# Second prefix tile's f product chunk by chunk, and chunk 0's products ahead of the second adaLN unit

## Chip, cores and metric

The kernel runs on the eight cores of one Trainium2 chip, with one program for all and different data on each. The metric is the device time of the slowest core, in microseconds.

## What is computed

One inference step of a one-layer trunk. The part that matters here:

```python
ada = cs @ w_ada[l] + b_ada[l]                      # cs = silu(c)
sh1, sc1, gt1, sh2, sc2, gt2 = jnp.split(ada[:, None, :], 6, axis=-1)
h = rmsnorm(x, g_pre_mix[l]) * (1.0 + sc1) + sh1
q, f, i, g, bg, cg, xv = jnp.split(h @ w_in, [...], axis=-1)
logf = jnp.logaddexp(jnp.log(lbh), jnp.log1p(-lbh) + jax.nn.log_sigmoid(z))   # z = f
ka = (1.0 - lbh) * jax.nn.sigmoid(-z)
# recurrence over the tokens, blockwise: b = cumsum(logf)
kd = k * jnp.exp(b_last[:, None] - b)
S_new = jnp.exp(b_last)[..., None] * S + jnp.einsum('blhk,blhv->bhkv', kd, v)
```

The readout, a short convolution, a merge of the branches and a gated MLP with a convolution follow. The model width is 1024, the state has 4 heads of 128 by 128, the prompt 1024 tokens; eight samples have 16 tokens each. All is float32.

## The kernel before

Each core owns 128 prompt tokens, 4 tokens ahead of them and one sample's 16 tokens (148 columns). It has no exchange with other cores: it computes the state that its own tokens start from out of the 896 tokens before them, as 7 prefix tiles of 128 tokens (PRE = 7), tile 0 being the latest. A tile needs two products with w_in, f and i (512 columns each), and from f the log of the forget gate.

The engines run separate programs in order and meet at semaphores. On TensorE (PE) the first stage goes through the model width in eight chunks of 128. For chunk a it takes an adaLN unit of 1 MB (`first_ada(a)`, 16 matmuls into p6), turns the result that DVE copied to `ada_rows` into columns (`first_columns(a)`, into p7), multiplies the own tokens' h of this chunk by the f and i columns of w_in (`own_f_i(a)`) and prefix tile 0 by them (`first_prefix(a)`, three passes of split operands for f and for i, six matmuls of 512 columns). DVE makes scale and shift of the chunk (`first_modulation`), ACT applies them to the own tokens (`own_h`) and writes the scaled weights rounded (`high_part`); DVE writes what the rounding left (`low_part`). `high_prefix(j)` and `low_prefix(j)` split a prefix tile's x in the same way. `lower_bound_rows` makes two rows of constants by one product each, which ACT copies away.

The bias of f and of i (shift times w_in) comes as a column out of `own_f_i`; DVE puts it on a diagonal (`bias_diagonal`), PE spreads it over rows (`bias_rows(0)` for f into p6, `bias_rows(1)` for i into p7) and ACT copies it to `c_rows` (`bias_row`).

Then a loop runs over the 7 tiles. For tile j PE takes the f product (`prefix_product(j, 0)`, 24 matmuls of 512 columns), the i product (`prefix_product(j, 1)`), a sum of log f over later tokens, kept in p7 (`suffix`), and the state (`state`, in p5); `mean_square(j)` gives the mean squares for the rms norm. ACT and DVE turn the f product into z (L872, semaphore z_rows), softplus, k, log f (L898, semaphore logf) and the i product into v rows (L904). ACT's program has `bias_row(0)`, then `rstd_of(1)` (waits for `mean_square(1)`), then the loop, which starts with tile 0's softplus. `suffix(0)` stands behind tile 1's two products; it is followed by tile 2's f product.

After the loop come the other products with streamed weights in the same way, to the end of the program.

PSUM has eight banks: pz (0 to 3) for products, p4 for mean squares, p5, p6, p7. ZF_BANK names the bank of each tile's f product.

Loads go through SP's queue in the order of LOADS, into 7 slots of 1 MB: SP waits until the slot's last user is done, and everything behind it waits too. X_AFTER says behind which load a prefix tile is issued, SECOND_HALF_AFTER the same of a half unit of w_in.

## Time and profile before

| | us |
|---|---|
| three runs | 443.64, 468.49, 514.24 (median 468.49) |
| the profiled execution | 442.64 |
| its span, slowest core (6) | 440.8 |
| spans of the eight cores | 438.6 to 440.8 |
| PE busy | 414.9 (94%) |
| DVE busy | 194.2 (44%) |
| ACT busy | 142.9 (32%) |

The span goes from the core's first to its last instruction. All rows are of core 6, where no other core is named. In rows of the timeline the first number is the start in us from the start of the span, the second the duration; the brackets at the end hold the idle time of the engine ahead of it and what ended it. PE counts two instructions for each float32 product and one for each product of split operands. The ends of matmuls are modelled, so of two pieces that follow one another the difference of their starts is the better measure.

### The profile page before, as it was taken

What the parts mean: (1) busy time and instruction counts of PE and PEld (TensorE: products, weight loads), DVE (VectorE), ACT (ScalarE), POOL (GpSimd) and SP (SyncE); (2) the same over time, 40 slices, a digit from 0 to 9 for tenths busy, and PEclk for the clock granted to TensorE, in tenths of its full rate; (3) what the DMA queues carried; (4) which work ended last, traced back from release to release, by engine and by line L of the source; (5) the groups of instructions that cost most, each with busy time, mean ns of one, the idle gap of its engine ahead of it and who ended that gap; (6) DMA issues with size and microseconds to landing.
All of it is one profiled execution on the core that took longest, in us unless ns stands there. A gap on an engine that the chain in (4) does not pass through costs nothing.

```text
span 440.8 us, 7361 instructions; the slowest of 8 cores (438.6 to 440.8 us)
## 1 busy us (share of the span) xinstructions
PE 414.9 (94%) x3016; PEld 374.8 (85%) x3016; DVE 194.2 (44%) x439; ACT 142.9 (32%) x316; POOL 8.2 (2%) x15
## 2 busy tenths in 40 slices
PE   0699999999999999999999999989999999999992
PEld 0377887866878899999899888959999999999992
DVE  3445476998657725865621423254432422300002
ACT  2245456666343446124532401244010101101111
POOL 1000000000000010000500000000000000000000
...
GB/s 196 314 322 240 326 345 331 204 171 51 257 211 76 1 193 206 254 148 220 225 158 129 192 288 321 339 328 335 345 292 274 239 258 253 263 225 242 65 1 55
DMA packets 15874, 98.00 MB, mean 222 GB/s; under 512 B 2016, under 2 KB 2400, under 8 KB 5600
## 3 DMA queue, kind: packets, MB, share of 16 engines
...
## 4 chain that ended last, share of the span: by engine, by line
PE 86%; DVE 6%; DMA 3%; ACT 2%; issue 1%; SPq 0%; DVEq 0%; ACTq 0%
PE p_products L1400 51%; PE p_products L1328 11%; PE p_products L1258 4%; DMA sb_raw_weights<-w_ada 3%; PE p L1237 2%; PE p_products L1369 2%; PE p L1211 2%; PE p_products L1316 2%; PE p L1316 1%; PE p L1353 1%; PE p L1576 1%; PE p L1516 1%; PE p L1224 1%; PE p L1247 1%; DVE sb_own_logf_steps L990 1%
## 5 line engine op out<-in xcount | busy, mean ns | idle before, releaser
L1400 PE MATMUL p_products<-sb_middle,sb_raw_weights 128*128 128x148 f32 x1216 | 159.1, 291 | 0.0
L1400 PEld LDWEIGHTS p_products<-sb_middle,sb_raw_weights 128*128 128x128 f32 x1216 | 156.3, 191 | 0.4
L1328 PE MATMUL p_products<-sb_weight_halves,sb_h_prefix_halves 128*128 128x512 f32 x288 | 69.0, 396 | 0.0
L1328 PEld LDWEIGHTS p_products<-sb_weight_halves,sb_h_prefix_halves 128*128 128x128 f32 x288 | 53.5, 188 | 14.3 <-issue 3.5
L1400 PE MATMUL p_products<-sb_hidden,sb_raw_weights 128*128 128x148 f32 x352 | 44.9, 289 | 0.0
L1400 PEld LDWEIGHTS p_products<-sb_hidden,sb_raw_weights 128*128 128x128 f32 x352 | 44.5, 190 | 0.0
L1198 DVE TENSOR_TENSOR sb_middle<-sb_middle,sb_rstd 128x592 f32<-128x592 f32 x2 | 1.5, 772 | 47.9 <-ACT sb_middle L648 47.9
L692 ACT ACTIVATE sb_gate_with_history<-p_products 128x296 f32<-128x296 f32 x11 | 4.6, 418 | 50.9 <-PE p_products L1400 47.7
L1169 DVE TENSOR_SCALAR sb_gate_with_history<-sb_gate_with_history,sb_constants 128x8 f32<-128x8 f32 x11 | 2.5, 231 | 41.3 <-ACT sb_gate_with_history L692 41.3
L1258 PE MATMUL p_products<-sb_middle,sb_raw_weights 128*128 128x149 f32 x128 | 20.2, 316 | 0.0
L1258 PEld LDWEIGHTS p_products<-sb_middle,sb_raw_weights 128*128 128x128 f32 x128 | 18.6, 208 | 0.1
L1400 PEld LDWEIGHTS p_products<-sb_merged,sb_raw_weights 128*128 128x128 f32 x128 | 16.3, 190 | 1.0 <-DVE sb_merged L1158 1.0
L1400 PE MATMUL p_products<-sb_merged,sb_raw_weights 128*128 128x148 f32 x128 | 16.9, 290 | 0.1
L522 ACT ACTIVATE sb_gate_softplus<-p_products 128x296 f32<-128x296 f32 x12 | 5.0, 415 | 35.0 <-PE p_products L1400 35.0
L522 ACT ACTIVATE sb_logf_steps<-sb_logf_steps 128x512 f32<-128x512 f32 x14 | 8.8, 632 | 20.9 <-DVE sb_logf_steps L872 16.7
L701 ACT ACTIVATE sb_ffn_squares<-p_products 128x296 f32<-128x296 f32 x4 | 1.7, 418 | 41.6 <-PE p_products L1400 41.6
L1177 DVE SCALAR_TENSOR_TENSOR sb_gate_conv<-sb_gate_with_history,sb_param_cols,sb_gate_conv 128x148 f32<-128x148 f32 x44 | 14.4, 370 | 0.8
L1127 DVE SCALAR_TENSOR_TENSOR sb_branch_gates<-p_products,sb_gate_softplus 128x296 f32<-128x296 f32 x8 | 3.7, 465 | 23.4 <-ACT sb_gate_softplus L524 23.4
L452 ACT ACTIVATE sb_middle<-sb_middle,sb_modulations 128x16 f32<-128x16 f32 (+1 forms) x16 | 6.3, 441 | 22.1 <-DVE sb_modulations L768 22.1
L749 DVE TENSOR_TENSOR sb_squares<-sb_squares 128x512 f32<-128x512 f32 (+5 forms) x24 | 11.7, 486 | 3.4 <-ACT sb_squares L424 2.8
L1237 PE MATMUL p<-sb_raw_weights,sb_silu_c 128*32 128x256 f32 x128 | 10.3, 447 | 2.9 <-DMA sb_raw_weights<-w_ada 2.9
L695 ACT ACTIVATE sb_gate_conv<-sb_gate_conv 128x296 f32<-128x296 f32 x11 | 4.9, 450 | 23.1 <-DVE sb_gate_conv L1177 23.1
(256 smaller groups left out, 510.2 us busy)
## 6 DMA issues: line engine op xcount, KB each, us to landing
...
```

Source lines behind the costliest of these rows:

```text
L452: last = act.activation(M[:, a, tokens], M[:, a, tokens], ACT.Identity, scale=scale1[:, a, c:c + 1], bias=shift1[:, a, c:c + 1])
L522: link(act.activation(t, z, ACT.Abs))
L695: act.activation(Y[:, i % 2], Y[:, i % 2], ACT.Silu).then_inc(sem("gate_silu"), 1)
L749: last = dve.tensor_tensor(sq[:, 0:half, 0:n], sq[:, 0:half, 0:n], sq[:, half:2 * half, 0:n], ALU.add)
L1177: last = dve.scalar_tensor_tensor(y[:, a], u, ffn_w[:, w, f:f + 1], y[:, a], ALU.mult, ALU.add)
L1211: last = pe.matmul(p6[COND * j:COND * (j + 1), :], silu_c[:, k, :], raw[:, n % RAW_SLOTS, j * 512:(j + 1) * 512], start=(k == 0), stop=(k ...
L1237: last = pe.matmul(p6[COND * j:COND * (j + 1), 0:2 * P], silu_c[:, k, :], raw[:, n % RAW_SLOTS, k * 2 * P:(k + 1) * 2 * P], start=(step == ...
L1258: last = pe.matmul(pz[:, m // 3, m % 3 * (T + 1):(m % 3 + 1) * (T + 1)], unit(a // 2)[:, at:at + P], M_bias[:, a, :], start=opens, stop=op ...
L1316: last = pe.matmul(bank, hp[:, 0, a, k, :], halves[:, k // 2, b, at:at + HW], start=(q == 0 and k == 0), stop=(q == 2 and k == KD - 1))
L1328: last = pe.matmul(zi(j) if part else zf(j), hp[:, j % 2, a, k, :], halves[:, k // 2, b, at:at + HW], start=(q == 0 and k == 0), stop=(q = ...
L1369: last = pe.matmul(pz[:, n % 4, i * T:(i + 1) * T], unit(PRODUCTS[n][0])[:, at:at + P], M[:, k, :], start=opens, stop=opens, skip_group_ch ...
L1400: last = pe.matmul(pz[:, bank, i * T:(i + 1) * T], unit(m)[:, at:at + P], moving[:, k0 + k, :], start=start, stop=stop, skip_group_check=n ...
```

## The change

Tile 1's f product no longer stands in the loop. It is taken chunk by chunk (`second_prefix(k)`, three matmuls), chunks 0 to 3 behind `first_prefix(3)` to `first_prefix(6)`, and chunks 4 to 7 behind `bias_rows(0)`. It collects in p7, so the chunks' columns move from p7 into the last four columns of p4, and both bias rows go through p6, one after the other. `suffix(0)`, which writes p7, waits for tile 1's z. Prefix tile 1 is loaded behind adaLN unit 3, not 5; its split is done in the first stage. `lower_bound_rows` and `own_f_i(0)` stand ahead of `first_ada(1)` on PE, and `first_prefix(0)` right behind it. `mean_square(0)` and `mean_square(1)`, with DVE's sums and ACT's squares for them, come later.

```diff
--- before.py
+++ after.py
@@ -106,11 +106,11 @@
     LOADS += [("main", _m)] + [("ada", _a) for _n, _product in enumerate(PRODUCTS) if _product[0] == _m
                                for _a in ADA_LATE.get(_n, ())]
 
-X_AFTER = {("ada", 1): 0, ("ada", 5): 1, ("ada", KD): 3, ("ada", KD + 2): 4, ("ada", KD + 4): 5, ("ada", KD + 6): 6}
+X_AFTER = {("ada", 1): 0, ("ada", 3): 1, ("ada", KD): 3, ("ada", KD + 2): 4, ("ada", KD + 4): 5, ("ada", KD + 6): 6}
 LOAD_OF = {unit: n for n, unit in enumerate(LOADS)}
 
 SECOND_HALF_AFTER = {("ada", 1): 1, ("ada", 3): 3, ("ada", 5): 5, ("main", 3): 7}
-ZF_BANK = (3, 0, 3, 0, 3, 0, 3)
+ZF_BANK = (3, None, 3, 0, 3, 0, 3)
 ZI_BANK = (None, 1, 2, 1, 2, 1, 2)
 
 
@@ -256,6 +256,7 @@
 
         pz = top.enter_context(nc.psum_tensor("p_products", [P, 4, 512], F32))
         p4, p5, p6, p7 = (top.enter_context(nc.psum_tensor(f"p_{n}", [P, 512], F32)) for n in range(4, 8))
+        columns_of_chunk = p4[:, 508:512]
 
         def pair(n):
 
@@ -303,7 +304,7 @@
                                      f32(fi_chunk(halves[:, c // 2, 0], c)), ALU.mult, ALU.subtract).then_inc(sem("w_lo"), 1)
 
         def zf(j):
-            return pz[:, ZF_BANK[j], :]
+            return p7[:, :] if j == 1 else pz[:, ZF_BANK[j], :]
 
         def zi(j):
             return pz[:, ZI_BANK[j], :] if j else p5[:, :]
@@ -465,29 +466,29 @@
                 act.wait_ge(sem("norm"), 1)
                 own_h(0)
                 high_part(act, 0)
-                own_h(1)
-                high_prefix(0)
                 act.wait_ge(sem("lb_mm"), 1)
                 act.activation(row_log_1mlb, pz[:, ZF_BANK[0], :], ACT.Copy).then_inc(sem("lb_rows"), 1)
                 act.wait_ge(sem("lb_mm"), 2)
                 act.activation(row_log_lb, p5[:, :], ACT.Copy).then_inc(sem("lb_rows"), 1)
+                high_prefix(0)
+                own_h(1)
                 high_part(act, 1)
                 own_h(2)
                 high_part(act, 2)
                 own_h(3)
                 high_part(act, 3)
+                high_prefix(1)
                 squares(1)
                 own_h(4)
                 high_part(act, 4)
                 own_h(5)
                 high_part(act, 5)
-                rstd_of(0)
                 own_h(6)
                 high_part(act, 6)
-                squares(2)
                 own_h(7)
                 high_part(act, 7)
-                high_prefix(1)
+                rstd_of(0)
+                squares(2)
 
                 def bias_columns():
 
@@ -513,7 +514,7 @@
 
                 def bias_row(part):
                     act.wait_ge(sem("c_mm"), part + 1)
-                    act.activation(c_rows[:, part], (p6, p7)[part][:, :], ACT.Copy).then_inc(sem("c_rows"), 1)
+                    act.activation(c_rows[:, part], p6[:, :], ACT.Copy).then_inc(sem("c_rows"), 1)
 
                 bias_row(0)
                 rstd_of(1)
@@ -762,8 +763,8 @@
 
                     dve.wait_ge(sem("chunk_T"), a + 1)
                     b_scale, b_shift = (b_ada[:, section, a:a + 1] for section in ADA_SECTIONS[0:2])
-                    link(dve.tensor_scalar(scale1[:, a], p7[:, 0:2], b_scale, 1.0, ALU.add, ALU.add))
-                    dve.tensor_scalar(shift1[:, a], p7[:, 2:4], b_shift, None, ALU.add).then_inc(sem("chunk_read"), 1)
+                    link(dve.tensor_scalar(scale1[:, a], columns_of_chunk[:, 0:2], b_scale, 1.0, ALU.add, ALU.add))
+                    dve.tensor_scalar(shift1[:, a], columns_of_chunk[:, 2:4], b_shift, None, ALU.add).then_inc(sem("chunk_read"), 1)
                     dve.wait_ge(sem("chunk_read"), a + 1)
                     dve.tensor_scalar(scale1[:, a], scale1[:, a], cols[:, COL["g_pre_mix"]][:, a:a + 1], None, ALU.mult) \
                         .then_inc(sem("mods"), 1)
@@ -824,10 +825,10 @@
                     .then_inc(sem("norm"), 1)
                 first_rows(0)
                 first_modulation(0)
+                low_part(dve, 0)
+                low_prefix(0)
                 first_rows(1)
                 first_modulation(1)
-                low_part(dve, 0)
-                low_prefix(0)
                 first_rows(2)
                 low_part(dve, 1)
                 first_modulation(2)
@@ -837,6 +838,7 @@
                 first_rows(4)
                 low_part(dve, 3)
                 first_modulation(4)
+                low_prefix(1)
                 sum_of_squares(1)
                 first_rows(5)
                 low_part(dve, 4)
@@ -847,11 +849,10 @@
                 first_rows(7)
                 low_part(dve, 6)
                 first_modulation(7)
-                sum_of_squares(2)
                 low_part(dve, 7)
                 bias_diagonal(0)
-                low_prefix(1)
                 bias_diagonal(1)
+                sum_of_squares(2)
 
                 def kd_of(j):
                     dve.wait_ge(sem("suffix_exp"), j + 1)
@@ -1206,7 +1207,7 @@
                     pe.wait_ge(sem(f"raw_in{n % RAW_SLOTS}"), 16 * landings(n))
                     if a == KD:
                         pe.wait_ge(sem("chunk_rows"), KD)
-                        pe.wait_ge(sem("c_rows"), 1)
+                        pe.wait_ge(sem("c_rows"), 2)
                     for j in range(4):
                         last = pe.matmul(p6[COND * j:COND * (j + 1), :], silu_c[:, k, :],
                                          raw[:, n % RAW_SLOTS, j * 512:(j + 1) * 512], start=(k == 0), stop=(k == KD - 1))
@@ -1244,7 +1245,7 @@
                     if a:
                         pe.wait_ge(sem("chunk_read"), a)
                     for half in range(2):
-                        last = pe.matmul(p7[:, 2 * half:2 * half + 2], ada_rows[:, half * P:(half + 1) * P], group_rows,
+                        last = pe.matmul(columns_of_chunk[:, 2 * half:2 * half + 2], ada_rows[:, half * P:(half + 1) * P], group_rows,
                                          start=True, stop=True)
                     last.then_inc(sem("chunk_T"), 1)
 
@@ -1296,7 +1297,9 @@
                 def bias_rows(part):
 
                     pe.wait_ge(sem("c_diagonal"), part + 1)
-                    pe.matmul((p6, p7)[part][:, :], ones, kd_rows[:, part], start=True, stop=True).then_inc(sem("c_mm"), 1)
+                    if part:
+                        pe.wait_ge(sem("c_rows"), 1)
+                    pe.matmul(p6[:, :], ones, kd_rows[:, part], start=True, stop=True).then_inc(sem("c_mm"), 1)
 
                 def lower_bound_rows():
 
@@ -1318,6 +1321,17 @@
                         if k == KD - 1:
                             last.then_inc(sem(done), 1)
 
+                def second_prefix(k):
+
+                    pe.wait_ge(sem("hp_lo"), 2)
+                    pe.wait_ge(sem("w_lo"), k + 1)
+                    at = k % 2 * 2 * HW
+                    for q, (a, b) in enumerate(PASSES):
+                        last = pe.matmul(zf(1), hp[:, 1, a, k, :], halves[:, k // 2, b, at:at + HW],
+                                         start=(q == 0 and k == 0), stop=(q == 2 and k == KD - 1))
+                    if k == KD - 1:
+                        last.then_inc(sem("zf_mm"), 1)
+
                 def prefix_product(j, part):
 
                     for q, (a, b) in enumerate(PASSES):
@@ -1335,7 +1349,7 @@
                     pe.wait_ge(sem("logf"), j + 1)
                     if j == 0:
                         pe.wait_ge(sem("triangles"), 2)
-                        pe.wait_ge(sem("c_rows"), 2)
+                        pe.wait_ge(sem("z_rows"), 2)
                     else:
                         pe.wait_ge(sem("suffix_exp"), j)
                         for half in range(2):
@@ -1407,12 +1421,12 @@
                 own_mean_square()
                 first_ada(0)
                 first_columns(0)
+                lower_bound_rows()
+                own_f_i(0)
                 first_ada(1)
+                first_prefix(0)
                 first_columns(1)
-                own_f_i(0)
-                lower_bound_rows()
                 first_ada(2)
-                first_prefix(0)
                 first_columns(2)
                 own_f_i(1)
                 first_ada(3)
@@ -1425,33 +1439,39 @@
                 own_f_i(3)
                 first_ada(5)
                 first_prefix(3)
+                second_prefix(0)
                 first_columns(5)
                 own_f_i(4)
-                mean_square(0)
                 first_ada(6)
                 first_prefix(4)
+                second_prefix(1)
                 first_columns(6)
                 own_f_i(5)
                 first_ada(7)
                 first_prefix(5)
+                second_prefix(2)
                 first_columns(7)
                 own_f_i(6)
+                pe.wait_ge(sem("chunk_read"), KD)
+                mean_square(0)
                 first_prefix(6)
+                second_prefix(3)
                 own_f_i(7)
-                mean_square(1)
                 first_prefix(7)
                 bias_rows(0)
+                for k in range(4, KD):
+                    second_prefix(k)
+                mean_square(1)
 
                 pending = list(range(KD, 2 * KD))
                 for j in range(PRE):
                     if j == 2:
                         suffix(0)
-                    if j >= 1:
+                    if j >= 2:
                         pe.wait_ge(sem("hp_hi"), j + 1)
-                        if j == 1:
+                        if j == 3:
                             pe.wait_ge(sem("bank0"), 1)
-                        else:
-                            pe.wait_ge(sem("z_rows"), j - 1)
+                        pe.wait_ge(sem("z_rows"), j - 1)
                         prefix_product(j, 0).then_inc(sem("zf_mm"), 1)
                     if j == 1:
                         bias_rows(1)
```

## Rows read from the trace of the kernel before

**Rows 1.** The page's first part: busy time, share of the span, instructions.
```profile
PE 414.9 (94%) x3016; PEld 374.8 (85%) x3016; DVE 194.2 (44%) x439; ACT 142.9 (32%) x316; POOL 8.2 (2%) x15
```

**Rows 2.** Timeline of PE, the start: start, duration, line, operation, shape, idle time before.
```profile
14.95 1.02 PE L1247 MATMUL p<-sb_constants,sb_ada_rows 128*128 128x2 f32 x4 [0.55 <-DVE sb_ada_rows L759]
18.03 1.94 PE L1237 MATMUL p<-sb_raw_weights,sb_silu_c 128*32 128x256 f32 x16 [2.06 <-DMA sb_raw_weights<-w_ada]
...
21.39 4.32 PE L1258 MATMUL p_products<-sb_middle,sb_raw_weights 128*128 128x149 f32 x16
25.50 1.78 PE L1305 MATMUL p_products<-sb_logf_steps,sb_constants 128*128 128x512 f32 x2
```

**Rows 3.** Timeline of PE, one chunk of the first stage and the next unit.
```profile
33.13 1.07 PE L1237 MATMUL p<-sb_raw_weights,sb_silu_c 128*32 128x256 f32 x16
34.13 0.96 PE L1316 MATMUL p_products<-sb_weight_halves,sb_h_prefix_halves 128*128 128x512 f32 x3
...
35.62 0.50 PE L1247 MATMUL p<-sb_constants,sb_ada_rows 128*128 128x2 f32 x4
35.98 2.27 PE L1258 MATMUL p_products<-sb_middle,sb_raw_weights 128*128 128x149 f32 x16
38.19 1.07 PE L1237 MATMUL p<-sb_raw_weights,sb_silu_c 128*32 128x256 f32 x16
```

**Rows 4.** Timeline of PE, from the bias rows to the one wait behind them.
```profile
63.46 1.02 PE L1299 MATMUL p<-sb_kd_rows,sb_constants 128*128 128x512 f32 x2
63.92 6.06 PE L1328 MATMUL p_products<-sb_weight_halves,sb_h_prefix_halves 128*128 128x512 f32 x24
69.81 1.02 PE L1299 MATMUL p<-sb_kd_rows,sb_constants 128*128 128x512 f32 x2
...
76.15 0.63 PE L1345 MATMUL p<-sb_logf_halves,sb_triangles 128*128 128x512 f32 x2
...
90.27 0.38 PE L1294 MATMUL p<-sb_constants,sb_squares 128*128 128x1 f32 x2 [0.53 <-DVE sb_squares L749]
```

**Rows 5.** Timelines of ACT (first three rows) and DVE, tile 0's chain.
```profile
65.02 0.25 ACT L438 ACTIVATE sb_rstd_of_tokens<-p,sb_eps 128x1 f32<-128x1 f32 x1
65.30 0.20 ACT L440 ACTIVATE sb_rstd_of_tokens<-sb_rstd_of_tokens 128x1 f32<-128x1 f32 x1
66.04 0.63 ACT L522 ACTIVATE sb_logf_steps<-sb_logf_steps 128x512 f32<-128x512 f32 x1 [0.53 <-DVE sb_logf_steps L872]
...
65.25 0.75 DVE L872 SCALAR_TENSOR_TENSOR sb_logf_steps<-p_products,sb_rstd_of_tokens,sb_bias_product_rows 128x512 f32<-128x512 f32 x1
74.66 0.69 DVE L898 TENSOR_TENSOR sb_logf_halves<-sb_logf_steps,sb_logf_halves 128x512 fp32r<-128x512 f32 x1
75.93 0.74 DVE L872 SCALAR_TENSOR_TENSOR sb_logf_steps<-p_products,sb_rstd_of_tokens,sb_bias_product_rows 128x512 f32<-128x512 f32 x1
```

**Rows 6.** Timeline of PE, the start, on core 2 (first row) and core 1.
```profile
21.12 3.76 PE L1258 MATMUL p_products<-sb_middle,sb_raw_weights 128*128 128x149 f32 x16
...
25.74 1.92 PE L1305 MATMUL p_products<-sb_logf_steps,sb_constants 128*128 128x512 f32 x2
27.45 1.20 PE L1305 MATMUL p<-sb_logf_steps,sb_constants 128*128 128x512 f32 x2
```

**Rows 7.** Loads of adaLN units 3 and 4: issues, and time to landing.
```profile
L357 SPq DMA_DIRECT2D sb_raw_weights<-w_ada x2: 697/704/711, 6.9 to 8.2; - x2
...
DMA to landing us min/median/max: 23.0/24.2/25.5
```

**Rows 8.** Cores 1, 6: PE's last matmuls, and windows (third number from the end: granted clock).
```profile
431.25 0.77 PE L1576 MATMUL p<-sb_ffn_squares,sb_constants 128*128 128x148 f32 x4 [0.51 <-ACT sb_ffn_squares L701]
434.00:435.00 1.00, 0.00 (x0) 0.00 (x0) 0.96 (x2) 0.00 (x0) 0.00 (x0) 0.50 0.00 0
...
432.40 0.77 PE L1576 MATMUL p<-sb_ffn_squares,sb_constants 128*128 128x148 f32 x4 [0.51 <-ACT sb_ffn_squares L701]
436.50:437.00 0.50, 0.00 (x0) 0.00 (x0) 0.50 (x1) 0.00 (x0) 0.00 (x0) 0.61 0.00 0
```

## The prediction

> **What bounds the kernel now.** I read the page's first part, then TensorE's timeline, then ACT's and DVE's timelines beside it, then transfers and clock. TensorE (PE) is busy for 94% of the span [rows 1], so a change gains only where PE idles or runs at the lower level of its clock, and loses where it makes PE idle.
>
> In the first stage PE idles 2.06 us for the second adaLN unit's load and 0.55 us for a copy of rows, and its matmuls run at half pace: the 16 matmuls of an adaLN unit take 1.94 us there [rows 2] and 1.07 us later [rows 3]. From 28 us to 63 us PE goes through eight chunks with no idle time, 5.06 us from one unit to the next [rows 3]. From 63 us there is one short wait, 0.53 us at 90.27 for a sum of squares on DVE [rows 4]. DVE and ACT are much closer behind than that suggests: tile 0's z starts on DVE at 65.25, its log f ends at 75.35 and tile 1's z at 76.67 [rows 5], while PE takes up `suffix(0)` at 76.15 [rows 4]. That chain is nearly as long as the 12.7 us of PE work between the bias rows at 63.46 and 76.15, so it is a second bound with about 1 us of slack.
>
> **What is gained: the start.** `lower_bound_rows` and `own_f_i(0)` now run between the first unit's columns and the second unit, where PE idles. The columns end at 14.95 + 1.02 = 15.97 [rows 2]. The diagonals that the lower-bound rows need come from DVE work ahead of the first unit's row copy, and ACT's own_h(0) hides under the two row products. At the lower level a row product costs 1.71 us from start to start (core 1, [rows 6]), so two 3.4 us, to 19.4; own_f_i(0) costs 4.11 us [rows 2], to 23.5. Before, the clock rose on this core late in the first row product (1.78 us, against 1.92 at the lower level throughout), about 5.7 us after own_f_i(0) began at 21.39. If it takes as long from 15.97 it rises at 21.7, and own_f_i(0) ends at 22.6; I take that and keep 23.5 as the other end. Then unit 1 (1.0), chunk 0's prefix products (1.5, from 34.13 to 35.62), columns (0.36) and unit 2 (1.0) [rows 3] reach 26.5. A new small wait follows, since unit 2's columns now stand right behind unit 2: 0.55 us for the row copy, as in rows 2. With the columns (0.36) and own_f_i(1) at 2.2 us [rows 3] PE comes to unit 3 at 29.6, or 30.5 at the other end.
>
> Unit 3 is issued at 6.91 and lands 23.0 us later, at 29.9; unit 4 at 8.15 + 25.5 = 33.65 [rows 7]. Unit 3 was used at 33.13 [rows 3], so the gain is 3.2 us, bounded by the load, or 2.6. SP now issues prefix tile 1 between the two. Unit 4 and the half unit ahead of it (1.5 MB) took 3.75 us, so a 0.5 MB tile costs 1.25 us (an estimate from these two landings) and unit 4 lands at 34.9, where PE arrives at 29.9 + 5.06 = 35.0. Later units wait for a buffer that own_f_i(1) frees, which now comes earlier. I take a gain of 3.0 us.
>
> **What is moved: the f product of tile 1.** It is 24 matmuls, 5.5 us or 0.229 us each: bias rows, which measure 0.86 us, and the 24 together fill 63.46 to 69.81 [rows 4]. The count doesn't change. Twelve go into chunks 3 to 6, ahead of `bias_rows(0)`, twelve behind it. The moved copy and subtraction of tile 1 on ACT and DVE lie beside PE's chunks and I cost them at nothing: without that cover they would be some 1.0 and 1.2 us, once. The shift of columns into p4 and of the second bias row into p6 costs nothing either: `bias_rows(1)` waits for ACT's copy of the first, which has 2.75 us of matmuls to hide in, and would cost 0.6 us without them.
>
> So `bias_rows(0)` starts at 63.46 - 3.0 + 2.75 - 0.1 (`mean_square(1)`, moved behind) = 63.1 and ends at 64.0. Twelve matmuls end at 66.7, `mean_square(1)` at 66.85, `bias_rows(1)` at 67.7, the i product of tile 1 (5.5) at 73.2. There PE takes up `suffix(0)`, which took 12.7 us before and takes 10.1 now, since half the cover has gone ahead of the bias rows.
>
> **What is added: two waits.** The first is on ACT. In its program rstd_of(1) stands ahead of tile 0's softplus and needs `mean_square(1)`, which used to be done at 62 and now comes at 66.85. From rstd_of(1)'s start to its end ACT needs 65.30 + 0.20 - 65.02 = 0.48 us, so the softplus starts at 67.35, not 66.04 [rows 5]: 1.3 us late. Queued behind it is the whole chain of tile 0 on ACT and DVE. DVE's own share, with sum_of_squares(2) now ahead of z, would be ready sooner (z at about 65.1).
>
> The second is on PE. Tile 1's f product now sits in p7, which `suffix(0)` overwrites, so `suffix(0)` waits for z_rows 2, that is for tile 1's z, and not just for log f of tile 0. That z ended at 76.67; 1.3 us later is 78.0 [rows 5], and `suffix(0)` starts at 78.05. PE arrives at 73.2: it idles 4.85 us. Everything of tile 2 stands behind it in PE's order. The length doesn't depend on the gain at the start, as PE and the chain both count from the bias rows. The net shift is 78.05 - 76.15 = 1.9 us later, in spite of the 3.0 us gained.
>
> **The clock after the stall.** The rows show what such an idle stretch does. At the end of the program, the granted clock fell from 1.00 to 0.50, from 2.4 to 1.2 GHz, within 2.0 us of core 1's last matmul (432.02 to 434.0) and 3.4 us of core 6's (433.17 to 436.6) [rows 8]; the other six cores lie between. A stall of 4.85 us is longer than all eight. In the first stage matmuls sped up some 3.2 us after dense work began on core 2 (its own_f_i(0) took 3.76 us; 4.32 is the time at the lower level throughout, so x + (4.32 - x) / 2 = 3.76 gives x = 3.2) and some 6.0 us after on core 1, whose dense work began at 21.63 (25.74 - 4.11) and whose second row product at 27.45 is the first that is faster, 1.20 against 1.92 us [rows 6]. At half pace that is 1.6 to 3.0 us lost; I take the middle, 2.3. On the same point the Trainium skill (TensorE: Matmul & The Clock Gate, section HAM oscillation — how this bites in real kernels) says that a wait between groups of matmuls puts the clock back, so that the next group starts cold; by that the sum is the one with the 2.3, and without it the 444.0 of the second case below. The fall at the end of this trace agrees; no row of before shows a fall in the middle.
>
> **The sum.** PE reached the sum of squares at 90.27 - 0.53 = 89.74 [rows 4]. It now does so at 89.74 + 1.9 + 2.3 = 93.94. DVE, 1.3 us later than before, is done at about 91.6, so the 0.53 us wait is gone: 93.94 - 90.27 = 3.7 us later. Behind that PE is the bound again, and the shift goes through to the end. The profiled execution took 442.64 us (span 440.8): 442.64 + 3.7 = 446.3. That execution lies 1.0 us under the lowest of the three timed runs, 443.64, and far under their median, 468.49; runs that spread from 443.64 to 514.24 aren't explained by work in the trace, and I forecast on the profiled execution's scale.
>
> **The rivals.**
> - The stall comes but the clock holds: suffix at 78.05, the sum of squares at 89.74 + 1.9 = 91.64, so +1.4 us: 444.0. For it: no stall in mid-program is to be seen. Against: all eight falls at the end took less than 4.85 us.
> - The other side, faster: tile 0's chain hides. Then PE's work is unchanged and the 3.0 us and the old 0.53 us are gained: about 439.2. It needs z of tile 1 by 73.2, 4.85 us before my sum; it breaks even where that z is ready 1.4 us earlier than summed and the clock holds. For it: before, the chain kept up with PE. Against: its instructions on ACT and DVE follow one another, so they can't be compressed, and rstd_of(1) alone delays it.
> - The loads set the pace, and the start gains little: with x tile 1 ahead, units 3 and 4 land later than summed. Every microsecond that isn't gained is added: with a gain of 0.5 us the time is 446.3 + 2.5 = 448.8. For it: unit 3's load is already where I have it ending the wait. Against: unit 4 had 4.5 us to spare before (33.65 against 38.19 [rows 3, 7]).
>
> **How the numbers follow.** My forecast has 0.55, with bounds of its own: gain 3.2 and 1.6 lost to the clock give 445.4, gain 2.6 and 3.0 lost 447.4. The clock holding has 0.15, the chain hiding 0.13, the slow loads 0.12, and 0.05 is left for what I haven't seen. The predicted time is 446.3. The range takes in the second case and most of the last, down to 442.0 for partial hiding and up to 449.5: about 0.8. About 2%, or 8.9 us, is what a measurement of this kernel can tell from no change; none of the four cases reaches 451.5 or 433.8. Slower by over 2% has 0.05, faster 0.03, within it 0.92.
>
> **What would show it.** In the profile after: adaLN unit 3 starting on PE near 30 (the gain at the start); the bias rows near 63.1 on this core; ACT's rstd_of(1) waiting for `mean_square(1)`; PE idle of 4 to 5 us ahead of `suffix(0)`, released by DVE's z line; a granted clock of 0.50 there, and the 24 matmuls behind it slower than 5.5 us; no wait at `mean_square(3)`. The forecast is wrong if that idle time is short, or if PE isn't about 3 us ahead at unit 3.

## The result, and the profile after

The changed kernel is slower: its ratio to the kernel before is 1.0177, with an interval of 1.0159 to 1.0195. Its profiled execution took 452.18 us (spans of the eight cores 446.3 to 450.4), against 442.64. With 3.7 us forecast and 7.9 measured by the ratio (0.0177 x 443.6), the time lies above the forecast's range, which ended at 449.5. Run again beside the experiments (e7), the same kernel gave 1.0133 (1.0111 to 1.0154).

Lines of the page of after (slowest core, 1), which answer to [rows 1]: busy time; granted clock and DMA share, both in tenths, in 40 slices of 11 us each.

```profile
PE 416.6 (92%) x3016; PEld 374.7 (83%) x3016; DVE 194.1 (43%) x439; ACT 142.6 (32%) x316; POOL 8.7 (2%) x15
...
PEclk9998899799999999999999999999999999999998
DMA  7999999305347015745653579999998888777201
```

PE's busy time grew by 1.7 us only; its share fell from 94% to 92%. So the time went into waiting. In the clock's row, the two 8s stand at 34 to 56 us and the 7 at 79 to 90 us. The waits of PE on that core, by line (total us, times, longest):

```profile
PE p L1238 <- DMA sb_raw_weights<-w_ada: 6.4, 4, 2.7
PE p L1359 <- DVE sb_logf_steps L873: 4.8, 1, 4.8
```

Two waits, then: 6.4 us for adaLN units (two short waits and two long ones), and 4.8 us for DVE's z, once. Only the second was forecast. Core 1's timeline of PE shows both (columns as in [rows 2]):

```profile
31.93 1.07 PE L1238 MATMUL p<-sb_raw_weights,sb_silu_c 128*32 128x256 f32 x16 [2.72 <-DMA sb_raw_weights<-w_ada]
32.93 1.65 PE L1319 MATMUL p_products<-sb_weight_halves,sb_h_prefix_halves 128*128 128x512 f32 x3
...
46.33 1.75 PE L1238 MATMUL p<-sb_raw_weights,sb_silu_c 128*32 128x256 f32 x16 [2.23 <-DMA sb_raw_weights<-w_ada]
48.01 1.65 PE L1319 MATMUL p_products<-sb_weight_halves,sb_h_prefix_halves 128*128 128x512 f32 x3
...
70.75 1.13 PE L1302 MATMUL p<-sb_kd_rows,sb_constants 128*128 128x512 f32 x2
71.31 3.33 PE L1330 MATMUL p<-sb_weight_halves,sb_h_prefix_halves 128*128 128x512 f32 x12
74.48 0.28 PE L1295 MATMUL p<-sb_constants,sb_squares 128*128 128x1 f32 x2
74.61 1.10 PE L1302 MATMUL p<-sb_kd_rows,sb_constants 128*128 128x512 f32 x2
75.16 6.03 PE L1342 MATMUL p_products<-sb_weight_halves,sb_h_prefix_halves 128*128 128x512 f32 x24
85.95 1.19 PE L1359 MATMUL p<-sb_logf_halves,sb_triangles 128*128 128x512 f32 x2 [4.77 <-DVE sb_logf_steps L873]
86.94 7.51 PE L1342 MATMUL p_products<-sb_weight_halves,sb_h_prefix_halves 128*128 128x512 f32 x24
94.30 0.28 PE L1295 MATMUL p<-sb_constants,sb_squares 128*128 128x1 f32 x2
...
101.81 0.28 PE L1295 MATMUL p<-sb_constants,sb_squares 128*128 128x1 f32 x2
```

Ahead of unit 3, at 31.93, and of unit 5, at 46.33, PE waits for the load; the f product of prefix tile 0 behind it takes 1.65 us both times, and unit 5 itself 1.75 us, where [rows 3] had 0.96 and 1.07. The bias rows come at 70.75. From there the forecast can be read line by line: twelve matmuls, `mean_square(1)`, the second bias row, the i product, a wait of 4.77 us, `suffix(0)` at 85.95, and 24 matmuls in 94.30 - 86.94 = 7.36 us in place of 5.5. No wait is left at `mean_square(3)` (101.81), where [rows 4] had 0.53 us.

Windows of the same core (busy time of PE, PEld, DVE, ACT and POOL, then granted clock, DMA share, GB/s):

```profile
30.00:32.00 2.00, 0.07 (x4) 0.07 (x8) 0.00 (x0) 2.00 (x5) 0.00 (x0) 1.00 0.97 330
32.00:34.00 2.00, 2.00 (x19) 1.22 (x20) 0.93 (x2) 0.12 (x1) 0.00 (x0) 0.73 0.99 367
34.00:36.00 2.00, 2.00 (x8) 1.61 (x6) 0.69 (x1) 0.00 (x0) 0.00 (x0) 0.50 1.09 367
...
85.00:90.00 5.00, 4.05 (x10) 3.21 (x11) 4.90 (x9) 2.38 (x4) 0.00 (x0) 0.50 0.32 111
```

On this core the clock falls to half level behind each long wait; the rows show it behind the load of unit 3 (0.73, then 0.50) and behind the stall (0.50 from 85 to 90). The wait that starts the chain late is on ACT (first two rows), and the z that ends PE's wait is the last row:

```profile
74.79 0.26 ACT L439 ACTIVATE sb_rstd_of_tokens<-p,sb_eps 128x1 f32<-128x1 f32 x1 [2.28 <-PE p L1295]
...
75.19 0.61 ACT L523 ACTIVATE sb_logf_steps<-sb_logf_steps 128x512 f32<-128x512 f32 x1
...
85.06 0.74 DVE L873 SCALAR_TENSOR_TENSOR sb_logf_steps<-p,sb_rstd_of_tokens,sb_bias_product_rows 128x512 f32<-128x512 f32 x1
```

rstd_of(1) waited 2.28 us for `mean_square(1)` at 74.48; tile 0's softplus follows it at 75.19, and tile 1's z starts at 85.06, 0.89 us ahead of `suffix(0)`.

To see what each part is worth over all cores, I cut each kernel's span at two marks on PE: the start of `bias_rows(0)`, and the start of the first streamed product behind the loop. All numbers are means of eight cores in one profiled execution, in us; the ratios come from the timed runs. e9 to e12 ran on another chip than e1 to e8.

| kernel | to the bias rows | from there to the streamed products | from there to the end | ratio to before (95% interval) |
|---|---|---|---|---|
| before | 62.40 | 86.81 | 290.13 | 1 |
| changed | 68.21 | 90.91 | 288.70 | 1.0177 (1.0159 to 1.0195) |
| e7 changed, run again | 66.14 | 90.92 | 288.68 | 1.0133 (1.0111 to 1.0154) |
| e1 start order alone | 62.01 | 86.82 | 289.76 | 0.9988 (0.9973 to 1.0003) |
| e3 early load alone | 62.97 | 86.81 | 290.19 | 0.9998 (0.9988 to 1.0007) |
| e2 change without the start order | 65.26 | 90.86 | 288.72 | 1.0133 (1.0110 to 1.0157) |
| e6 change, load late | 64.13 | 90.89 | 288.68 | 1.0096 (1.0067 to 1.0125) |
| e9 change, units held | 66.66 | 91.00 | 288.64 | 1.0142 (1.0116 to 1.0168) |
| e11 start order, 0.5 MB less | 61.12 | 86.80 | 289.37 | 0.9969 (0.9952 to 0.9985) |
| e12 change, 1 MB less | 61.99 | 90.61 | 288.80 | 1.0044 (1.0022 to 1.0065) |
| e4 change, rstd later | 65.72 | 88.72 | 288.78 | 1.0121 (1.0085 to 1.0157) |
| e5 change, stall filled | 65.98 | 88.64 | 288.96 | 1.0124 (1.0101 to 1.0146) |
| e8 change, stall covered (cores 0 to 5) | 66.17 | 88.20 | 288.71 | none |
| e10 all of it undone | 65.59 | 86.16 | 289.92 | 1.0039 (1.0024 to 1.0053) |

Against before, the changed kernel is 5.8 us later at the bias rows, loses 4.1 us more up to the streamed products, and gets 1.4 us back behind them. Of the 5.8 us, 2.65 are matmuls moved ahead of the bias rows (2.75 less `mean_square(1)`); 3.2 are lost in place of the 3.0 that were to be gained. On the mean of its eight cores unit 3 still starts 1.1 us earlier than in before (30.95 against 32.05); then PE waits 0.9 us for unit 4 and 2.3 us for unit 5, and the clock falls five times on four of the cores, which costs some 1.6 us each (core 1: 6.69 us from unit 3 to unit 4 without the wait, against 5.06 in [rows 3]), 1.0 us on the mean. e8 has no ratio, and its row holds cores 0 to 5 alone, because two cores were disturbed in five of its six timed runs, the profiled one (cores 6 and 7) among them; the sixth took 447.96 us. The first column scatters: in the five executions whose first stage is that of the changed kernel it lies between 65.67 and 68.21 (66.3 in the mean; all eight cores of e8 taken), and from core to core by some 4 us. As the slowest core sets the time, that scatter costs too. In part it is the pace of the loads: in the first 44 us a core moved 12.3 MB on the mean in the changed kernel and 12.8 MB in e7 (the sizes of the transfers in the traces), with the DMA engines busy from 8 us on in both. Of before, by contrast, the eight spans lay within 2.2 us.

### The profile page after: what moved, and what is told of

It reads as the page before. It is cut to its first block, busy times and chain, and to the rows that moved or that the text cites. A ratio compares the mean times of both kernels' runs of the same rounds, so it can differ in the third digit from the quotient of the medians.

```text
span 450.4 us, 7369 instructions; the slowest of 8 cores (446.3 to 450.4 us)
## 1 busy us (share of the span) xinstructions
PE 416.6 (92%) x3016; PEld 374.7 (83%) x3016; DVE 194.1 (43%) x439; ACT 142.6 (32%) x316; POOL 8.7 (2%) x15
## 4 chain that ended last, share of the span: by engine, by line
PE 82%; DMA 7%; DVE 5%; ACT 3%; SPq 1%; issue 1%; DVEq 0%; ACTq 0%
PE p_products L1414 50%; PE p_products L1342 13%; DMA sb_raw_weights<-w_ada 4%; DMA sb_x_prefix<-x_prefix 4%; PE p_products L1259 2%; PE p_products L1383 2%; PE p L1212 2%; PE p L1367 1%; PE p_products L1319 1%; PE p L1330 1%; PE p L1596 1%; PE p L1319 1%; PE p L1536 1%; PE p L1225 1%; PE p L1359 1%; PE p L1238 1%
## 5 line engine op out<-in xcount | busy, mean ns | idle before, releaser
L1414 PE MATMUL p_products<-sb_middle,sb_raw_weights 128*128 128x148 f32 x1216 | 157.4, 289 | 0.0
L1414 PEld LDWEIGHTS p_products<-sb_middle,sb_raw_weights 128*128 128x128 f32 x1216 | 154.6, 189 | 0.4
L1342 PE MATMUL p_products<-sb_weight_halves,sb_h_prefix_halves 128*128 128x512 f32 x264 | 64.8, 403 | 0.0
L1342 PEld LDWEIGHTS p_products<-sb_weight_halves,sb_h_prefix_halves 128*128 128x128 f32 x264 | 50.5, 194 | 13.5 <-issue 3.0
L1259 PE MATMUL p_products<-sb_middle,sb_raw_weights 128*128 128x149 f32 x128 | 18.0, 294 | 0.0
L1259 PEld LDWEIGHTS p_products<-sb_middle,sb_raw_weights 128*128 128x128 f32 x128 | 16.9, 191 | 0.9 <-ACT sb_middle L457 0.5
L303 DVE SCALAR_TENSOR_TENSOR sb_weight_halves<-sb_raw_weights,sb_modulations,sb_weight_halves 128x1024 fp32r<-128x1024 f32 x8 | 10.2, 1280 | 6.2 <-ACT sb_weight_halves L296 6.2
```

The lines of the kernel that those rows point to most:

```text
L303: dve.scalar_tensor_tensor(fi_chunk(halves[:, c // 2, 1], c), fi_chunk(unit(c // 2), c), scale1[:, c, 0:1], f32(fi_chunk(halves[:, c // 2, ...
L1259: last = pe.matmul(pz[:, m // 3, m % 3 * (T + 1):(m % 3 + 1) * (T + 1)], unit(a // 2)[:, at:at + P], M_bias[:, a, :], start=opens, stop=op ...
L1342: last = pe.matmul(zi(j) if part else zf(j), hp[:, j % 2, a, k, :], halves[:, k // 2, b, at:at + HW], start=(q == 0 and k == 0), stop=(q = ...
L1414: last = pe.matmul(pz[:, bank, i * T:(i + 1) * T], unit(m)[:, at:at + P], moving[:, k0 + k, :], start=start, stop=stop, skip_group_check=n ...
```

## The experiments

### The start alone, and the early load alone (e1, e3)

e1 is the kernel before with the diff's first part only: on PE, and with the order that ACT and DVE need for it.

```diff
                 first_ada(0)
                 first_columns(0)
+                lower_bound_rows()
+                own_f_i(0)
                 first_ada(1)
+                first_prefix(0)
                 first_columns(1)
-                own_f_i(0)
-                lower_bound_rows()
                 first_ada(2)
-                first_prefix(0)
```

> The kernel before with only the new order of the start (lower-bound rows and own_f_i(0) ahead of adaLN unit 1, chunk 0's prefix products right behind it); prefix tile 1 is loaded behind unit 5 as before, its f product stays in the loop. Theory 1 (the early load of prefix tile 1 holds the adaLN units up, the new order alone is good): units 3, 4 and 5 land as before, PE reaches unit 3 near 30 and keeps some 2 to 3 us of it to the bias rows, which start near 60.5 to 61.5 on core 6; ratio to before 0.993 to 0.996. Theory 2 (loads set the pace in any order, and a PE that comes earlier only waits for them): PE waits 2 us and more for units 3 to 5, the clock falls there, the bias rows start at 63 or later; ratio 0.999 to 1.006.

Measured: 0.9988 (0.9973 to 1.0003), bias rows at 62.01, so 0.4 us gained and not 3.0, between the two cases expected. PE does come to unit 3 early, and waits there 0.9 to 2.6 us. Unit 3 still starts 1.7 us earlier than in before on the mean; most of that goes again, in waits of 0.4 to 1.6 us at unit 6 on five cores and by the clock, which falls behind the wait at unit 3 on three. The loads give the pace, even with prefix tile 1 where it was.

e3 is the kernel before with one entry of X_AFTER moved, ("ada", 5): 1 to ("ada", 3): 1.

> The kernel before with one thing changed: prefix tile 1 is issued behind adaLN unit 3 and no longer behind unit 5. Theory 1: unit 4 lands 2 to 3 us later (36 to 37 on core 6, was 33.65) and unit 5 at 42 to 44 (was 40.5); PE, which uses unit 5 at 43.25, waits 0 to 1.5 us; ratio 1.000 to 1.004. Theory 2 (the place of that tile doesn't matter): units 4 and 5 land at most 1.3 us later, no wait on PE; ratio 0.999 to 1.001.

Measured: 0.9998 (0.9988 to 1.0007), bias rows 0.6 us later, no wait at unit 2 or any later one. An early load costs nothing as long as PE isn't early as well: the old start left it the slack.

### The change without the start order (e2)

PE, ACT and DVE take the start in the order of before again; all else is the changed kernel.

```diff
                 first_columns(0)
-                lower_bound_rows()
-                own_f_i(0)
                 first_ada(1)
-                first_prefix(0)
                 first_columns(1)
+                own_f_i(0)
+                lower_bound_rows()
                 first_ada(2)
+                first_prefix(0)
```

> The changed kernel with the start in the order of before: what is left is tile 1's f product taken in chunks 3 to 7 and the early load of prefix tile 1. Both theories: PE idles 4.8 us ahead of suffix(0) and the clock falls, as the length of that wait doesn't depend on the start; from the bias rows to the mean square of tile 3 some 31 us, against 26.8 before. Theory 1: with no gain at the start PE comes to units 4 and 5 some 3 us later than in the changed kernel, so it waits under 1.5 us for them in sum; bias rows 2.7 to 4 us later than before (2.75 us of that the moved matmuls); ratio 1.014 to 1.019, about that of the changed kernel. Theory 2 gives the same here: 1.014 to 1.019. Were the time clearly under 1.012, the stall would be cheaper than I have it.

Measured: a ratio of 1.0133, just under the 1.014 to 1.019 expected; bias rows at 65.26, 2.86 us behind before, which is the 2.75 us of tile 1's twelve matmuls moved ahead of them, with little wait for loads (1.07 us at unit 5 on one core, at most 0.25 elsewhere); 90.86 us behind that. So the second column's loss of 4.1 us belongs to tile 1's f product and what was moved for it (the early load leaves that column as it was, by e3), and the start order gave the whole change nothing to set against it.

### The load of prefix tile 1 behind unit 5 again, and units 6 and 7 held back (e6, e9)

e6 is the changed kernel with the old entry of X_AFTER; tile 1's split on ACT and DVE and `second_prefix(0)` come one chunk later, as the data does.

```diff
-X_AFTER = {("ada", 1): 0, ("ada", 3): 1, ...
+X_AFTER = {("ada", 1): 0, ("ada", 5): 1, ...
...
                 first_prefix(3)
-                second_prefix(0)
...
                 first_prefix(4)
+                second_prefix(0)
                 second_prefix(1)
```

> The changed kernel with prefix tile 1 loaded behind adaLN unit 5 again, as before the change; its split comes one chunk later on ACT and DVE, and chunk 0's matmuls of its product one chunk later on PE. Theory 1 (that load, ahead of units 4 and 5, makes PE wait): the waits for units 4 and 5 (3 us in sum in the changed kernel) go, bias rows 2.5 to 4 us earlier than in the changed kernel, ratio 0.006 to 0.009 under it. Theory 2 (loads set the pace in any order): the wait moves to unit 6, as in the run of the new start alone; bias rows less than 1.5 us earlier, ratio within 0.003 of the changed kernel's.

Beside it, the changed kernel once more:

> The changed kernel itself, unaltered, so that the runs beside it have a reference on their own chip. Its stretch from the bias rows to the mean square of tile 3 should again take 31 us (wait of 4.77 us on every core, clock down behind it). The first stage should vary, as it hangs on loads: bias rows 3 to 6 us later than before. Ratio to before 1.013 to 1.019.

Measured: e7 has its waits at units 3, 4 and 5 (up to 2.35 us each) and the 4.77 us on all eight cores. In e6 the waits at units 4 and 5 are gone but for 0.3 us, a wait of 0.6 to 1.9 us at unit 6 is new on seven cores, and the bias rows come at 64.13, 2.0 us ahead of e7. With e10's 65.59, which has the same first stage, the two late-load executions give 64.9 in the mean against 66.3: some 1.5 us. That lies between the two cases expected and nearer to the second, which also had the wait move to unit 6. 0.5 MB at the 305 GB/s of this stretch is 1.7 us.

But why does unit 5 land so late? On core 6 of after it landed at 44.3 us (its issue and its time to landing), where PE at the forecast's pace wanted it at 35.0 + 5.06 = 40.1. Either later loads, issued at 29 to 31 us, share the DMA engines with it, or the bytes issued ahead of it just take that long. e9 holds two of the later loads back, and with them what stands behind them in SP's queue:

```diff
+                    if kind == "ada" and u in (6, 7):
+                        hold("own_chunk", u - 3)
```

> The changed kernel, with one thing more: SP holds the load of adaLN unit 6 until own_f_i(2) is done and that of unit 7 until own_f_i(3) is done, so that some 2 MB which were issued at about 29 to 31 us no longer stand beside unit 5's load on the 16 engines; what is issued ahead of unit 5 is unaltered. Theory 1 (later loads share the engines with unit 5 and slow it): the wait of PE at adaLN unit 5, 0.2 to 2.2 us on the cores of the changed kernel run again, falls under 0.5 us on every core, unit 5 starts at 39 to 41 and not at 41 to 44.5, the bias rows come at about 64.5 in place of 66.1 (mean of the cores), ratio to the kernel before about 1.010. Theory 2 (only the bytes issued ahead of unit 5 count): waits at units 4 and 5 as in the changed kernel, bias rows at 66 or later, ratio 1.013 or above. Under either, a wait at unit 6 or 7 can be new; if it takes up what unit 5 gains, the holding is no cure, and the start of unit 5 alone decides between the two.

Measured: no cure. Bias rows at 66.66, ratio 1.0142 (1.0116 to 1.0168), as in the second case expected. Timeline of PE, core 6, units 3, 4 and 5:

```profile
30.02 1.07 PE L1240 MATMUL p<-sb_raw_weights,sb_silu_c 128*32 128x256 f32 x16 [1.90 <-DMA sb_raw_weights<-w_ada]
...
36.76 1.07 PE L1240 MATMUL p<-sb_raw_weights,sb_silu_c 128*32 128x256 f32 x16 [1.61 <-DMA sb_raw_weights<-w_ada]
...
44.29 1.07 PE L1240 MATMUL p<-sb_raw_weights,sb_silu_c 128*32 128x256 f32 x16 [2.41 <-DMA sb_raw_weights<-w_ada]
```

Unit 5 still starts at 42 to 45 us, behind waits of up to 2.8 us. So units 6 and 7 are not what makes it late, as far as they were held: unit 6 is issued at 36.0 us on the mean in place of 29 to 30, which is still 7 us ahead of unit 5's landing. But it isn't shown either that only what is issued ahead counts. e3 has the same loads ahead of unit 5. There unit 5 lands at 40.4 us on the mean, when a core has moved 11.4 MB; in e7 it lands at 42.8 us and after 12.4 MB, in e9 at 43.4 us and after 12.1 MB. So where PE comes early and the loads are issued early, 0.7 to 1.0 MB from behind unit 5 goes ahead of its landing. Whether that delays it stays open.

### Fewer bytes (e11, e12)

If bytes are the cause, taking bytes away must bring the forecast's gain back. e12 is the changed kernel without the loads of prefix tiles 0 and 1 (e11: e1 without that of tile 0); POOL fills their places.

```diff
                 def x_tile(j):
+                    if j in (0, 1):
+                        return
...
+                for j in (0, 1):
+                    pool.memset(xp[:, j], 0.5).then_inc(sem(f"x_in{j}"), 16)
```

> The changed kernel, but prefix tiles 0 and 1 aren't loaded: POOL fills their place with a constant (the result is then another, and only the time is read). So 1 MB less stands ahead of units 4 and 5 on the DMA engines, 3.4 us at 305 GB/s; every other instruction is the same. Theory 1 (the failed step of the forecast is the loads): PE goes without waits from unit 3 on, at 28 or so, a chunk every 5.06 us and from unit 5 on 5.74, and reaches the bias rows at 60.5 to 62.5, against 66.1 in the changed kernel and about 62.0 in the forecast (both bias rows and what follows then as in the changed kernel: 15.2 us from the bias rows to suffix(0), 4.77 us of it waiting, and 31.0 us to mean_square(3)); ratio 1.003 to 1.006, which is the forecast's 446.3 against 442.64. Theory 2 (something else in the new order, on PE, ACT or DVE, takes those 4 us): bias rows at 65 or later, ratio 1.011 or above.

> The kernel before with the new start order alone (whose ratio was 0.9988 and whose bias rows came at 62.0, mean of the cores), but prefix tile 0 isn't loaded: POOL fills its place with a constant at about 8 us (the result is then another, and only the time is read). So 0.5 MB less stands ahead of adaLN units 2 to 6 on the DMA engines; PE, ACT and DVE have the same instructions. Theory 1 (the gain of 3.0 us that was forecast from the new order of the start is there on PE, and the loads hold it back): 0.5 MB at the 305 GB/s of that stretch is 1.7 us, so the waits of PE at units 3 and 6 (0.9 to 2.6 and 0 to 1.6 us) go to near nothing, unit 3 starts at 28 to 28.5, the bias rows come at 60 to 60.7, ratio 0.994 to 0.996. Theory 2 (PE or the chain of DVE and ACT holds the start back, and the loads end just when they are needed): bias rows stay at 61.7 to 62.3, ratio 0.998 to 1.000.

Measured: e12's bias rows come at 61.99 on the mean of the cores. The forecast's arithmetic, 63.46 to 63.1 on core 6, is 0.36 us less than before, so 62.04 on the mean. The ratio is 1.0044 (1.0022 to 1.0065), as expected; the expectation's last half sentence, which equates that with 446.3 against 442.64, is wrong (that is 1.0083), and what makes up the difference stands in the next section. Timeline of PE, core 6, the units 3 to 6, the bias rows and `suffix(0)`:

```profile
27.81 1.07 PE L1242 MATMUL p<-sb_raw_weights,sb_silu_c 128*32 128x256 f32 x16
...
32.88 1.07 PE L1242 MATMUL p<-sb_raw_weights,sb_silu_c 128*32 128x256 f32 x16
...
38.10 1.07 PE L1242 MATMUL p<-sb_raw_weights,sb_silu_c 128*32 128x256 f32 x16
...
43.86 1.07 PE L1242 MATMUL p<-sb_raw_weights,sb_silu_c 128*32 128x256 f32 x16
...
60.96 1.13 PE L1306 MATMUL p<-sb_kd_rows,sb_constants 128*128 128x512 f32 x2
...
76.15 1.19 PE L1363 MATMUL p<-sb_logf_halves,sb_triangles 128*128 128x512 f32 x2 [4.77 <-DVE sb_logf_steps L877]
```

A unit every 5.1 to 5.8 us with no wait (0.7 us at most on the other cores), and then the same stall. On the mean of the cores unit 3 starts at 28.91, 3.1 us ahead of before: the 3.0 us of the forecast. So PE, ACT and DVE keep the forecast's pace once the loads are out of the way; e12 takes away 1 MB, though, where the change put 0.5 MB ahead, so it doesn't say that those 0.5 MB alone are the cause. e11 gained less than expected: bias rows at 61.12, 0.9 us ahead of e1 and not 1.3 to 2, ratio 0.9969 (0.9952 to 0.9985); waits of up to 2.5 us at unit 3 and of 0.4 to 1.4 us at unit 6 remain, so 0.5 MB was not enough there.

### The stall at `suffix(0)` (e4, e5, e8, e10)

e4 moves rstd_of(1) behind tile 0's first softplus on ACT, so that the wait for `mean_square(1)` no longer delays it.

```diff
                 bias_row(0)
-                rstd_of(1)
...
+                    if j == 0:
+                        rstd_of(1)
```

> The changed kernel with ACT's rstd_of(1) moved behind tile 0's first softplus, so that this no longer waits for mean_square(1) on PE. If that wait delays the chain as summed, the softplus starts 1.6 us earlier against the bias rows, PE idles 3.1 us ahead of suffix(0) in place of 4.8, and the time falls by 1.6 us, by more (up to 4 us) on a core whose clock then doesn't fall: ratio to before 1.009 to 1.014. If ACT's wait is hidden behind DVE, PE still idles 4.8 us and the ratio is that of the changed kernel, 1.016 to 1.020.

Measured: the wait falls from 4.77 us to between 3.16 and 3.19, 1.6 us less (core 6):

```profile
80.65 0.70 PE L1360 MATMUL p<-sb_logf_halves,sb_triangles 128*128 128x512 f32 x2 [3.19 <-DVE sb_logf_steps L874]
```

The second column falls by 2.2 us, to 88.72: 1.6 of the wait, the rest by the clock, which is back sooner behind the shorter wait (`suffix(0)` takes 0.54 us and the 24 matmuls 7.08 on core 6, against 0.99 and 7.36 on core 1 of after). The ratio, 1.0121, didn't follow as far as the profile did; its interval is wide.

e5 fills the stall: 18 matmuls that nobody needs, ahead of `suffix(0)`.

```diff
                     if j == 2:
+                        pe.wait_ge(sem("bank0"), 1)
+                        for n in range(18):
+                            pe.matmul(pz[:, 0, :], hp[:, 1, 0, n % KD, :], halves[:, n % SPLIT, 0, 0:HW], start=True, stop=True)
                         suffix(0)
```

> The changed kernel with 18 needless matmuls of 512 columns (some 4.0 us, their results are used by nothing) in the PSUM bank that is free, put right ahead of suffix(0), where PE idles 4.77 us. suffix(0) still starts when tile 1's z is there. If the second half of the loss is the clock that falls in that idle time: it doesn't fall, the stretch from suffix(0) to the mean square of tile 3 shrinks from 15.8 to 13.6 us, and the time falls by 2 to 2.4 us: ratio 0.005 under that of the changed kernel beside it. If the clock isn't what makes the matmuls behind the wait slow: no gain, ratio unchanged.

Measured, timeline of PE and one window on core 6 (the filling is L1471):

```profile
77.63 4.24 PE L1471 MATMUL p_products<-sb_weight_halves,sb_h_prefix_halves 128*128 128x512 f32 x18
82.57 0.70 PE L1359 MATMUL p<-sb_logf_halves,sb_triangles 128*128 128x512 f32 x2 [0.70 <-DVE sb_logf_steps L873]
83.11 5.65 PE L1342 MATMUL p_products<-sb_weight_halves,sb_h_prefix_halves 128*128 128x512 f32 x24
88.60 0.28 PE L1295 MATMUL p<-sb_constants,sb_squares 128*128 128x1 f32 x2
...
85.00:90.00 5.00, 5.00 (x25) 4.15 (x24) 4.49 (x7) 2.33 (x4) 0.00 (x0) 1.00 0.26 93
```

0.70 us of the wait is left, the 24 matmuls behind it take 88.60 - 83.11 = 5.49 us in place of 7.36, and the clock holds at 1.00. `suffix(0)` starts no earlier, since the chain on ACT and DVE is the same: from the bias rows to `mean_square(3)` the eight cores need 28.71 us, against 31.02 in e7. These 2.3 us are the clock's share by itself. The ratio, 1.0124, lies 0.001 under e7's and not the 0.005 expected. On the mean of the eight spans the profiled execution is 2.2 us shorter than e7's (443.6 against 445.7), but the time is that of the slowest core, and there are three runs of each; that the stretch is worth 2.3 us is shown by the profile and not by the time.

e8 takes e4's edit and puts tile 2's f product ahead of `suffix(0)`, as useful filling (tile 2's split of x comes earlier for it).

```diff
                 for j in range(PRE):
-                    if j == 2:
-                        suffix(0)
                     if j >= 2:
...
                         prefix_product(j, 0).then_inc(sem("zf_mm"), 1)
+                    if j == 2:
+                        suffix(0)
```

> The changed kernel with rstd_of(1) behind tile 0's softplus and, beside that, PE taking tile 2's f product ahead of suffix(0) in place of behind it; ACT and DVE split tile 2's x earlier for it. If the order of PE's program is the whole cause of the second half of the loss, PE no longer idles ahead of suffix(0), the clock holds, and from the bias rows to the mean square of tile 3 it takes 25.5 to 27 us (31 in the changed kernel, 26.8 before); what is left over the kernel before is the first stage alone, ratio 1.002 to 1.008. If the chain of ACT and DVE is the bound whatever PE does, a wait of 2 us or more turns up behind suffix(0), and the stretch takes 28 us or more, ratio over 1.009.

Measured: no wait at `suffix(0)` any more, and 26.63 us from the bias rows to `mean_square(3)` against 26.80 in before. But a new wait of 2.65 us stands at `mean_square(3)` for DVE's squares, and on five of the six cores the clock fell behind it, as on core 1:

```profile
78.45 0.63 PE L1364 MATMUL p<-sb_logf_halves,sb_triangles 128*128 128x512 f32 x2
...
89.36 0.58 PE L1300 MATMUL p<-sb_constants,sb_squares 128*128 128x1 f32 x2 [2.64 <-DVE sb_squares L752]
89.88 3.64 PE L1217 MATMUL p<-sb_raw_weights,sb_silu_c 128*32 128x512 f32 x16
```

The 16 matmuls of an adaLN unit take 3.64 us there, against 1.92 in e10's timeline below. So the stall was not removed but moved, to a place where it costs less. The ratio expected, 1.002 to 1.008, stays untested.

e10 takes it all away: e6's late load, e8's order, and `mean_square(3)` behind the adaLN units that followed it, which then run during DVE's squares.

```diff
                     for a in pending[:ADA_AFTER[j]]:
                         ada(a)
                     pending = pending[ADA_AFTER[j]:]
+                    if j == 2:
+                        mean_square(3)
```

> The changed kernel with every cause that the runs so far found taken away at once: prefix tile 1 is loaded behind adaLN unit 5 again (its split and chunk 0's product one chunk later), rstd_of(1) stands behind tile 0's first softplus, tile 2's f product ahead of suffix(0), and mean_square(3) behind the two adaLN units that followed it, which then cover the wait of 2.65 us for tile 3's squares that the kernel with the covered stall showed. Tile 1's f product stays where the change put it, half of it in the first stage. If the account is complete, the terms add: bias rows at 64.1 (as with the late load alone), from there to mean_square(3) 26.6 + 0.2 or so with the two units, 1.92 us, done ahead of it: 88.9 us on the scale on which the kernel before has 89.2 with the units still to come at 89.7. The ratio is then 0.997 to 1.003, no difference to the kernel before. If something else of the change costs time (the shared bank of the bias rows, the columns in p4, work on DVE in another order), the ratio stays at 1.005 or above, and the place is to be seen in the stretch from the bias rows to the product behind mean_square(3). If tile 1's early f product is worth something by itself, the ratio is 0.995 or below.

Measured: 1.0039 (1.0024 to 1.0053), between the first two cases. Timeline of PE, core 6:

```profile
88.98 1.92 PE L1217 MATMUL p<-sb_raw_weights,sb_silu_c 128*32 128x512 f32 x16
91.69 0.38 PE L1300 MATMUL p<-sb_constants,sb_squares 128*128 128x1 f32 x2 [0.79 <-DVE sb_squares L752]
...
98.86 0.73 PE L1361 MATMUL p<-sb_logf_halves,sb_triangles 128*128 128x512 f32 x2 [1.20 <-DVE sb_logf_halves L904]
```

The second column is 86.16 us, 0.65 less than before. With 2.75 us of its work moved ahead of the bias rows it should be 86.81 - 2.75 = 84.06, had that work been on the path. The difference of 2.1 us is in the two waits, 0.79 and 1.20 us, both for DVE. So the moved product buys nothing: behind the bias rows the chain on DVE and ACT is the bound as soon as PE gets 1 us ahead, and PE's matmuls taken earlier only make the bias rows later. Of the versions that load everything none beats the kernel before clearly; e1 is the nearest, with 0.9988.

## Why the prediction was wrong, step by step

- **The gain at the start, 3.0 us: wrong.** This is the step that failed. PE does come early: on core 6 of after it is ready for unit 3 at 28.8 (its start at 31.13 less a wait of 2.35), where the forecast had 29.6 for PE and 29.9 for the load. But "unit 4 lands at 34.9" became 36.6, and "later units wait for a buffer that own_f_i(1) frees, which now comes earlier" took the issue of a load for its landing, so that the waits at units 4 and 5 were put at nothing. Unit 5 on core 6, before and after (issue, then us to landing):

```profile
L357 SPq DMA_DIRECT2D sb_raw_weights<-w_ada x1: 328/328/328, 33.4 to 33.4; - x1
...
DMA to landing us min/median/max: 7.1/7.1/7.1
...
L358 SPq DMA_DIRECT2D sb_raw_weights<-w_ada x1: 327/327/327, 29.0 to 29.0; - x1
...
DMA to landing us min/median/max: 15.3/15.3/15.3
```

It was issued 4.4 us earlier and landed at 44.3, 3.8 us later than before (40.5). With the bias rows of after at 68.21, 5.8 us behind before and not 0.4 ahead, this step alone is 6.2 us off on that execution and 4.3 on the mean of five.
- **What stood against it in the trace of before.** Windows of before, core 6, columns as above; the last two numbers are DMA share and GB/s:

```profile
8.00:20.00 12.00, 5.72 (x38) 2.62 (x38) 5.90 (x16) 3.48 (x8) 0.75 (x2) 1.00 0.99 297
20.00:30.00 10.00, 9.49 (x44) 7.08 (x45) 4.02 (x8) 4.30 (x8) 0.00 (x0) 1.00 1.01 304
30.00:40.00 10.00, 10.00 (x86) 8.01 (x85) 4.74 (x11) 5.22 (x11) 0.00 (x0) 1.00 0.76 265
40.00:50.00 10.00, 10.00 (x87) 8.18 (x86) 5.64 (x14) 4.71 (x13) 0.00 (x0) 1.00 1.01 306
50.00:60.00 10.00, 10.00 (x75) 8.59 (x74) 5.88 (x13) 5.82 (x12) 0.00 (x0) 1.00 1.00 350
```

The 16 DMA engines are busy throughout, but for a part of 30 to 40 us (0.76). An estimate from these rows: their idle time is 0.24 x 10 = 2.4 us. A start 3.0 us earlier asks for all loads 3.0 us earlier, and prefix tile 1, 0.5 MB at about 305 GB/s, for 1.7 us more; that is 4.7 us of the engines where 2.4 are free, and most of those lie behind the landings of units 3 and 4 (29.9 and 33.65). So the loads had to be 2.3 us late, or more; unit 5 on core 6 landed 4.2 us behind the 40.1 that the forecast's pace wanted. The forecast instead priced prefix tile 1 at 1.25 us from two landings, which would be 420 GB/s, and let everything behind it come as early as PE asked. In e3, where PE goes as in before, the landings of units 3 and 4 lie 5.5 us apart on the mean of the cores, against 3.9 in before, so the price was 1.6 us. The Trainium skill (DMA: Bandwidth & Descriptors, section Specifications) gives about 358 GB/s as a core's limit at the memory; an estimate by its figure prices prefix tile 1 at 1.5 us. The windows above stay below it (350 at most), but core 6 of e7 moved 363 GB/s from 50 to 60 us, and there the measurement decides.
- **The rival "the loads set the pace"** had the right mechanism and 0.12. Its size was off: it let the gain shrink to 0.5 us. e1 shows that much (0.4) even without the early load, and the early load then turns the gain into a loss, about 1.5 us by e6 and e10, more in the slowest core.
- **Tile 1's f product: right.** 2.75 us ahead of the bias rows (2.86 in e2, with little else in it).
- **The wait of rstd_of(1), and PE's idle time at `suffix(0)`: right.** 4.85 us forecast, 4.77 measured on all eight cores and in every kernel that keeps this part. Of it, 1.3 us was put down to rstd_of(1); taking it off the chain gave 1.6 (e4).
- **The clock: right.** 2.3 us forecast, between 1.6 and 3.0; 2.3 by e5 on the mean, and 1.5 to 2.8 on single cores of e7, so that the middle of the range was met this closely by luck. The granted clock reads 0.50 behind the stall. The Trainium skill (TensorE: Matmul & The Clock Gate, section HAM oscillation — how this bites in real kernels) says that a group of matmuls behind such a wait starts cold, and the trace agrees. That no row of before shows a fall in the middle holds for the rows that the prediction had; the trace of before has one, without any wait (last section).
- **No wait at `mean_square(3)`: right.** From the bias rows to it, 30.8 us follows from the forecast's numbers; after has 31.0 on the mean.
- **"Behind that the shift goes through to the end": wrong by 1.4 us, in the other direction.** In before the clock falls on seven of eight cores between 225 and 245 us, which costs 1.6 us each (290.3 us to the end on these cores, 288.7 on the eighth); in after it holds on all eight. So with the loads out of the way the forecast would have been too high: e12 has +3.4 at the streamed products (-0.4 and +3.8, for 3.7), then -1.3, which is 2.1 us in all, against 0.0044 x 443.6 = 2.0 by the ratio.
